# Looking up picked indices in the top-k routing stage with integer tags

### Which function is being tuned?

```python
q = (xb @ wq).reshape(TB, PK_HEADS, 2, PK_HALF)
s = jnp.einsum('thcd,hcnd->thcn', q, keys).astype(jnp.float32)
sv, si = lax.top_k(s, PK_TOPK)                       # 16 of 128, for each head and half
cand = (sv[:, :, 0, :, None] + sv[:, :, 1, None, :]).reshape(TB, PK_HEADS, PK_TOPK * PK_TOPK)
cidx = (si[:, :, 0, :, None] * PK_NKEYS + si[:, :, 1, None, :]).reshape(TB, PK_HEADS, PK_TOPK * PK_TOPK)
tv, ti = lax.top_k(cand, PK_TOPK)                    # 16 of 256, for each head
eidx = jnp.take_along_axis(cidx, ti, axis=-1).reshape(TB, PK_HEADS * PK_TOPK)
gate = jax.nn.softmax(tv, axis=-1).reshape(TB, PK_HEADS * PK_TOPK)
```

### What was edited?

A tag is 128 times a position. Each of the 16 indices of a head and half gets its position's tag by an exclusive or, which the index (below 128) leaves apart. A pick's position, shifted to the same place, is then put in by a second exclusive or over all 16: only the entry of that position loses its tag, and is the least of the 16. A minimum over the 16 gives the index. Both steps are on VectorE, and GpSimd only sums candidates.

```diff
--- before.py
+++ after.py
@@ -1710,11 +1710,11 @@
             stg = arena[:, 0:2 * P * TG].rearrange("p (s e t) -> p s e t", s=2, e=P)
             cands = [arena[:, a:a + 2048].rearrange("p (h n) -> p h n", h=PK_HEADS) for a in (10752, 12800, 14848)]
             rest = arena[:, W_AT:ARENA]
-            SIf = rest[:, 0:256].rearrange("p (h c n) -> p h c n", h=PK_HEADS, c=2)
+            tagged = rest[:, 0:256].bitcast(U32).rearrange("p (h c n) -> p h c n", h=PK_HEADS, c=2)
+            tags = rest[:, 768:768 + TOPK].bitcast(U32)
             TV = rest[:, 256:384].rearrange("p (h n) -> p h n", h=PK_HEADS)
             TI = rest[:, 384:512].bitcast(U32).rearrange("p (h n) -> p h n", h=PK_HEADS)
             TA = rest[:, 512:768].bitcast(U32).rearrange("p (c n) -> p c n", c=2)
-            TAf = rest[:, 768:1024].rearrange("p (c n) -> p c n", c=2)
             route = rest[:, 1024:1408].rearrange("p (k n) -> p k n", k=3)
             ex = rest[:, 1408:1536].rearrange("p (h n) -> p h n", h=PK_HEADS)
             sums = rest[:, 1536:1552]
@@ -1733,9 +1733,9 @@
             SPREAD = OCTS // (TILES - 1)
             tile_of = lambda o: o * OCT // P
             gathered = {3: (slice(0, P), gidx_a, ggate_a), 4: (slice(0, SAMP), gidx_b, ggate_b)}
-            with stage(nc, "v_steps", "cand_ready", "shifted", "exp_done", "eq_ready", "looked_up", "route_ready", "t_done", "t_out",
+            with stage(nc, "v_steps", "cand_ready", "shifted", "exp_done", "route_ready", "t_done", "t_out",
                        "onehots_ready", "b_ready", "g_done", "g_out", "g_saved0", "g_saved1", "b_picks", "b_halved") as (
-                    block, v_steps, cand_ready, shifted, exp_done, eq_ready, looked_up, route_ready, t_done, t_out,
+                    block, v_steps, cand_ready, shifted, exp_done, route_ready, t_done, t_out,
                     onehots_ready, b_ready, g_done, g_out, g_saved0, g_saved1, b_picks, b_halved):
                 g_saved = (g_saved0, g_saved1)
 
@@ -1744,7 +1744,8 @@
                     return range((n - 1) * SPREAD + first, (n - 1) * SPREAD + first + count) if n else ()
 
                 def lookup(n, c, r):
-                    return cands[n % 2 if c == 0 else 2][r]
+
+                    return cands[n % 2 if c == 0 else 2][r].bitcast(U32).rearrange("p h (j a) -> p h j a", a=TOPK)
 
                 @block.tensor
                 def _(pe):
@@ -1824,14 +1825,8 @@
                         pool.tensor_tensor(cands[n % 2][r].rearrange("p h (a b) -> p h a b", a=TOPK), bc(v[:, :, 0], 3, TOPK), bc(v[:, :, 1], 2, TOPK),
                                            ALU.add).then_inc(cand_ready, 1)
                     candidates(0)
-                    for n in range(TILES):
-                        r = slice(0, min(P, TOK - order[n] * P))
-                        if n + 1 < TILES:
-                            candidates(n + 1)
-                        for c in range(2):
-                            e = lookup(n, c, r).rearrange("p h (j a) -> p h j a", a=TOPK)
-                            pool.wait_ge(eq_ready, 2 * n + c + 1)
-                            pool.tensor_tensor(e, e, bc(SIf[r, :, c], 2, TOPK), ALU.mult).then_inc(looked_up, 1)
+                    for n in range(1, TILES):
+                        candidates(n)
 
                 @block.vector
                 def _(dve):
@@ -1845,11 +1840,12 @@
                                 dve.wait_ge(g_done, 2 * (o - NAB + 1))
                             dve.tensor_tensor(ABs[o % NAB], bc(bc(C("iota"), 1, OCT), 1, 2), bc(routeT[:, 0:2, o * OCT:(o + 1) * OCT], 3, P),
                                               ALU.is_equal).then_inc(onehots_ready, 1)
+                    st.link(dve.tensor_scalar(tags, C("iota")[:, 0:TOPK], float(PK_KEYS), None, ALU.mult))
                     for n, i in enumerate(order):
                         w = min(P, TOK - i * P)
                         r = slice(0, w)
                         src = cands[n % 2][r]
-                        st.did(dve.tensor_copy(SIf[r].rearrange("p h c n -> p (h c n)"), SI[r, i].rearrange("p c n -> p (c n)")))
+                        st.did(dve.tensor_tensor(tagged[r].rearrange("p h c n -> p (h c) n"), SI[r, i], bc(tags[r], 1, 2 * PK_HEADS), ALU.bitwise_xor))
                         dve.wait_ge(cand_ready, n + 1)
 
                         for m, step in enumerate((lambda h: dve.max(TV[r, h, 0:8], src[:, h]),
@@ -1865,20 +1861,19 @@
                         dve.tensor_tensor(ex[r], TV[r], TV[r, :, 0:1].broadcast_to([w, PK_HEADS, TOPK]), ALU.subtract).then_inc(shifted, 1)
                         onehots(n, 8, 1)
                         ti = TI[r].rearrange("p h n -> p (h n)")
-                        st.did(dve.tensor_scalar(TA[r, 0], ti, 4, None, ALU.logical_shift_right))
-                        st.did(dve.tensor_scalar(TA[r, 1], ti, 15, None, ALU.bitwise_and))
+                        st.did(dve.tensor_scalar(TA[r, 0], ti, 0xF0, 3, ALU.bitwise_and, ALU.logical_shift_left))
+                        st.did(dve.tensor_scalar(TA[r, 1], ti, 15, 7, ALU.bitwise_and, ALU.logical_shift_left))
                         st.settle()
-                        st.link(dve.tensor_copy(TAf[r], TA[r]))
                         for c in range(2):
                             onehots(n, 9 + c, 1)
-                            dve.tensor_tensor(lookup(n, c, r).rearrange("p h (j a) -> p (h j) a", a=TOPK), bc(C("iota")[r, 0:TOPK], 1, P),
-                                              bc(TAf[r, c], 2, TOPK), ALU.is_equal).then_inc(eq_ready, 1)
+                            st.did(dve.tensor_tensor(lookup(n, c, r), bc(tagged[r, :, c], 2, TOPK),
+                                                     bc(TA[r, c].rearrange("p (h j) -> p h j", h=PK_HEADS), 3, TOPK), ALU.bitwise_xor))
                         onehots(n, 11, 1)
                         if 1 <= n <= DT:
                             dve.wait_ge(t_out, n)
+                        st.settle()
                         for c in range(2):
-                            dve.wait_ge(looked_up, 2 * n + c + 1)
-                            st.did(dve.tensor_reduce(route[r, c], lookup(n, c, r).rearrange("p h (j a) -> p (h j) a", a=TOPK), AX.X, ALU.add))
+                            st.did(dve.tensor_reduce(route[r, c].rearrange("p (h j) -> p h j", h=PK_HEADS), lookup(n, c, r), AX.X, ALU.min))
                         dve.wait_ge(exp_done, n + 1)
                         st.link(dve.tensor_reduce(sums[r, 0:8], ex[r], AX.X, ALU.add))
                         st.link(dve.reciprocal(sums[r, 8:16], sums[r, 0:8]))
```

### What did one profiled run look like?

The page is one execution under the profiler, slowest core; times in us unless marked ns, Lnnn a source line. Parts: engine busy times, 40 slices in busy tenths (PEclk is TensorE's granted clock), DMA queues, the critical chain, the costliest instruction groups (busy, mean ns, idle before and its releaser), DMA issues. The chain is left out here.

```text
span 4928.9 us, 77796 instructions
## 1 busy us (share of the span) xinstructions
PE 3884.1 (79%) x29074; PEld 3547.1 (72%) x29074; DVE 3518.4 (71%) x5442; ACT 1761.3 (36%) x3508; POOL 2247.3 (46%) x1148
## 2 busy tenths in 40 slices
PE   6957384783469999999979664848744799999998
PEld 5945374783469999999969444837644799999997
DVE  2064644389979999999920646353899799999998
ACT  2131211225744444444321312112266344444443
POOL 2300020222268888888722000102232688888886
PEclk9976685897889999999989657859878899999999
DMA  3211000212489999999821200011034899999997
GB/s 107 69 36 55 1 12 11 79 35 64 107 285 339 342 337 346 337 344 337 302 77 53 67 24 2 12 38 60 27 85 103 319 341 342 340 343 337 344 337 270
DMA packets 474211, 870.87 MB, mean 177 GB/s; under 512 B 223073, under 2 KB 279201, under 8 KB 473089
## 3 DMA queue, kind: packets, MB, share of 16 engines
q1 hardware_dynamic: 363392, 465.13, 28.4%
q0 software_dynamic: 110592, 402.70, 22.4%
HBM read 805.56 MB, written 61.58 MB: 176 GB/s over the span
## 5 line engine op out<-in xcount | busy, mean ns | idle before, releaser
L2103 DVE SCALAR_TENSOR_TENSOR arena<-arena 128x1024 f32<-128x1024 f32 x384 | 1025.6, 2671 | 2.6 <-DMA arena<-u_rows,arena 2.6
L2029 POOL TENSOR_TENSOR u_split<-arena,u_split 128x1024 fp32r<-128x1024 f32 x256 | 684.9, 2676 | 114.5 <-ACT u_split L1976 111.8
L154 PE MATMUL ps<-x_split,u_split 128*128 128x384 f32 x2048 | 689.5, 337 | 54.9 <-POOL u_split L2029 54.9
L156 PE MATMUL ps<-x_split,u_split 128*128 128x384 f32 x2048 | 688.6, 336 | 0.0
L155 PE MATMUL ps<-x_split,u_split 128*128 128x384 f32 x2048 | 688.3, 336 | 0.0
L2022 POOL DMA_INDIRECT arena<-u_rows,arena x384 | 618.5, 1611 | 122.1 <-issue 64.5
L2073 PE MATMUL ps<-w_split,c_split 128*128 128x512 f32 x1536 | 600.1, 391 | 0.0
L2072 PE MATMUL ps<-w_split,c_split 128*128 128x512 f32 x1536 | 599.8, 390 | 0.0
L2071 PE MATMUL ps<-w_split,c_split 128*128 128x512 f32 x1536 | 597.4, 389 | 0.0
L2025 POOL DMA_INDIRECT arena<-pk_v,arena x384 | 465.1, 1211 | 165.1 <-DVE arena L2111 85.3
L2111 DVE SCALAR_TENSOR_TENSOR arena<-arena 128x1024 f32<-128x1024 f32 x384 | 484.1, 1286 | 8.2 <-DMA arena<-pk_v,arena 7.9
(11 more groups left out here) (367 smaller groups left out, 8504.9 us busy)
## 6 DMA issues: line engine op xcount, KB each, us to landing
arena<-pk_u SPq DMA_DIRECT2D x256, 512.0 KB, 4.5
arena<-pk_v SPq DMA_DIRECT2D x256, 512.0 KB, 7.0
g_scratch<-arena SPq DMA_DIRECT2D x24, 2048.0 KB, 11.3
arena<-g_scratch SPq DMA_DIRECT2D x128, 384.0 KB, 5.3
arena<-w_in SPq DMA_DIRECT2D x28, 1024.0 KB, 5.4
arena<-pk_wq SPq DMA_DIRECT2D x16, 1024.0 KB, 6.4
arena<-cache_k SPq DMA_DIRECT2D x32, 256.0 KB, 2.7
arena<-cache_v SPq DMA_DIRECT2D x32, 256.0 KB, 3.5
```

Of the source, the lines that this page charges most:

```text
L154: pe.matmul(out, lhi, rhi, start=(n == 0), stop=False)
L156: last = pe.matmul(out, llo, rhi, start=False, stop=(n == len(terms) - 1))
L2029: pool.tensor_tensor(us[:, e, 1], u_raw[:, e], us[:, e, 0].bitcast(F32), ALU.subtract).then_inc(u_ready, 1)
L2103: dve.scalar_tensor_tensor(ug[:, m], ug[:, m], 1.0, xt[:, member[m]], ALU.mult, ALU.mult, accum_out=hid[:, m:m + 1]).then_inc(dot_done, 1)
```

### How fast was the old version?

| | |
|---|---|
| median of 3 runs | 4923.58 us (4915.21 to 4934.86) |
| the profiled execution's own time | 4930.68 us |
| its span | 4928.9 us |
| TensorE busy | 3884.1 us (79%) |
| VectorE busy | 3518.4 us (71%) |
| GpSimd busy | 2247.3 us (46%) |
| ScalarE busy | 1761.3 us (36%) |
| mean granted TensorE clock | 0.877 of full speed |

### Faster or slower?

The kernel now needs 1.3% less time.

| | before | after |
|---|---|---|
| median of 4 runs | 4921.14 us (4915.21 to 4934.86) | 4866.16 us (4862.3 to 4868.56) |
| span of the profiled execution | 4928.9 us | 4863.4 us |
| routing stage, first layer | 285.5 us | 255.3 us |
| routing stage, second layer | 285.4 us | 255.3 us |

The kernel became faster: the ratio of the runs is 0.987, with a 95% interval of 0.9855 to 0.9885, which is 57 to 71 us. (It is not the quotient of the two medians, which is 0.989.) The medians differ by 55.0 us and the profiled spans by 65.5 us. The kernel before has one run more here than in its first table. Runs of one kernel differ by up to 20 us, so the lengths of the stages say more closely what the change gave.

The account below looks back on a forecast made before the run. VectorE was taken to bound the routing stage. Held compares 35 us, waits 26 us and conversions 3 us, less about 1 us for tagging and 3.5 us at the stage's start, net 60 us, giving 4864 us, range 4848 to 4886 us.

Parts of the forecast that it names:

- VectorE sets the pace of the stage: Routing stage: VectorE busy 52.60 of 55 us, ScalarE 41.03; what VectorE loses per token tile, the stage loses.
- A compare held from 2.28 to 6.62 us: Routing-stage compare starting during GpSimd's multiply loses 4.34 us, once in four of five tiles; 8 x 4.34 = 35 us.
- Waits of 26 us on the path: VectorE's sums wait for GpSimd's multiply: 30.9 us over both layers, less 2 x 2.2 for the last tile.
- The integer operations cost what the float ones cost: Routing lookup on VectorE: exclusive or and minimum over 2048 elements expected at the same 2.28 us as compare and sum.
- the way to the other side: Routing lookup: integer passes at half rate cost 91 us against 60 gained, time 4955 us; chance of slower 0.03.
- Tagging and tags held at the stage's start: Stage start: tagging may also be held behind GpSimd's second sum, 3.5 us per layer at even odds, counted as 3.5 us.
- The last tile's gain ends with its last one-hot: Last tile of each routing stage: its 2.2 us wait ends behind the last one-hot, off the path, so not counted.
- The net of 60 us: Both routing stages: gains of 35, 26 and 3 us less about 1 us of tagging and 3.5 us at the start.

### Why was the prediction right?

The main cause of the measured gain is that GpSimd no longer multiplies beside VectorE, the engine that sets the pace of the routing stage. With the multiply taken out of the old float form, whose compare became a minimum of the same length, the stage fell from 285.4 to 253.4 us, against 255.3 us with the change. With the multiply still running beside but its result not waited for, it fell to 275.4 us only. So of 32 us per layer, taken away in this order, 10 us were waits for the multiply and 22 us were VectorE instructions that stood still while it ran; the integer form gives back about 2 us.

Most steps of the prediction held. One term, the tagging at the start of the stage, was too small, and a gain at the end of the stage was not in the sum. The two nearly cancel, so that the total of 60 us came out as close as it did is partly luck.

- VectorE sets the pace of the stage: right. A saving on it arrived in full, and so did a cost. With the multiply as one more VectorE pass of 2.28 us, ten times per layer, the stage took 276.0 us against 253.4 us with no multiply at all.
- A compare held from 2.28 to 6.62 us, 4.34 us in four tiles per layer, 35 us in all: right in size, and in kind with one correction. A compare was held in three tiles only. In the tile of 64 tokens the second compare went ahead of the multiply in its 2.28 us, and the one-hot behind it was held and took 6.59 us; the loss is the same. After, all 20 of the exclusive-or passes lie between 2.276 and 2.292 us. Holding was worth more than that when the waits were removed first, 44 us: in the first tile of each layer a product of 128 elements then ran into the multiply and took 4.11 us instead of 0.29 us. The split between waits and holding thus depends on which goes first; their sum does not.
- Waits of 26 us on the path: right as part of the sum. Removed alone, with the holding left in, they gave 20 us. What the prediction did not say is why the multiply was late: in most tiles it took 6.5 us and not 4.5 us because a pass of VectorE held it, as the last section shows.
- The integer operations cost what the float ones cost: right. The exclusive or over 2048 elements takes 2.28 us as the compare did, and the minimum 2.28 us as the sum did, so the way to the other side (half rate, 4955 us) did not come. The Trainium skill, "DVE: scalar operands, raw-bit mode, write accounting and state across instructions", section "Raw-bit mode", calls exclusive or exact on the 32-bit lane, which is what the tags need; the traces here show its time and not its exactness.
- Tagging and tags held at the stage's start, taken at even odds with 3.5 us in all: this term was too small, and it is the step that missed. Tags and first tagging take 7.51 us where the first conversion took 3.80 us, in both layers, 7.4 us in all: the hold that was given even odds came, at 3.7 us per layer. With GpSimd's second candidate sum set behind the first tagging, the tagging took 0.43 us and the stage 252 us.
- The last tile's gain ends with its last one-hot: right, but the end came a little earlier than that, which the sum put at nothing. The stage ends 14.4 us after ScalarE's last copy before, and 14.3 us after it with the change. But from the end of the last one-hot to the end of that copy it took 6.95 us before and 5.2 us after. From 1368 to 1374 us before, the granted clock was 0.51, about its level of 1.2 GHz, after TensorE had stood idle for 6.33 us; from 1335 to 1340 us after, it was 1.00, the level of 2.4 GHz, and TensorE had stood idle for 1.66 us. The held-up one-hot is not the only way to the slower matmuls: without the multiply TensorE stood idle for 2.0 us there in both layers, and the same matmuls took 3.50 us in one and 2.05 us in the other. So this gain is measured, but these runs don't show that the change must bring it. These 1.7 us per layer, 3.5 us in all, about make up for what the tagging cost beyond the 3.5 us assumed.
- The net of 60 us: the two stages gave 60.3 us. The medians moved by 55.0 us and the profiled spans by 65.5 us; in the latter 4.8 us lie ahead of the first changed instruction. That the median before lay at 4921.14 us and not at the 4923.58 us from which the forecast was reckoned is spread of the runs.

The end of the first layer's stage, as ScalarE's wait for the last one-hot and TensorE's last 16 matmuls show it, before and then after:

```profile
1367.77 2.44 ACT L1789 ACTIVATE arena<-arena 128x128 f32<-128x128 f32 x8 [4.99 <-DVE arena L1846]
1370.27 3.78 PE L1769 MATMUL ps<-arena 128*128 128x128 f32 x16 [6.33 <-ACT arena L1789]
...
1334.68 2.44 ACT L1790 ACTIVATE arena<-arena 128x128 f32<-128x128 f32 x8 [0.32 <-DVE arena L1841]
1337.18 2.05 PE L1770 MATMUL ps<-arena 128*128 128x128 f32 x16 [1.66 <-ACT arena L1790]
```

What the integer tags are for: they don't run faster, they need one VectorE pass fewer. The full lookup in floats on VectorE alone took 20.7 us per layer more than the change and only 9.4 us less than before. Taking the multiply from GpSimd is worth the gain in full because the tags make the multiply unnecessary.

### What carries over to other kernels?

- Where VectorE sets the pace, an instruction given to GpSimd is not free: read the longest against the median duration of VectorE's two-input instructions (here 6.6 against 2.28 us) and look for what GpSimd runs at those times. A reduction with one input is a good neighbour for it (2.2 us each beside the multiply), a two-input pass is not, and GpSimd's instruction loses time to such a pass as well.
- Before moving GpSimd's work back to VectorE, count the passes that it adds. The plain move was worth 19 us over the two layers here; a form of the lookup that needs no third pass was worth 60 us.
- The order of two instructions can be worth more than the shorter one takes: 3.4 us per layer lay in whether GpSimd's sum of 3.7 us ran beside or behind a VectorE instruction of 0.4 us.

### What did the runs show of the hardware that was not expected?

The holding goes both ways. The prediction took GpSimd's multiply as one of 6.52 us and counted only what VectorE loses to it. But undisturbed a multiply over 2048 elements takes 4.50 us. From the timelines of the kernel before, first the first tile, then the second, then the tile of 64 tokens:

```profile
1125.83 2.29 DVE L1874 TENSOR_TENSOR arena<-cst,arena 128x2048 f32<-128x2048 f32 x1
1125.99 6.48 POOL L1834 TENSOR_TENSOR arena<-arena 128x2048 f32<-128x2048 f32 x1 [15.04 <-DVE arena L1874]
1132.43 4.50 POOL L1834 TENSOR_TENSOR arena<-arena 128x2048 f32<-128x2048 f32 x1
1132.50 2.29 DVE L1881 TENSOR_REDUCE arena<-arena 128x128 f32<-128x2048 f32 x1 [4.39 <-POOL arena L1834]
...
1188.83 2.28 DVE L1846 TENSOR_TENSOR arena<-cst,arena 128x2048 f32<-128x2048 f32 x1
1188.98 6.51 POOL L1834 TENSOR_TENSOR arena<-arena 128x2048 f32<-128x2048 f32 x1 [2.22 <-DVE arena L1874]
...
1297.18 2.28 DVE L1846 TENSOR_TENSOR arena<-cst,arena 128x2048 f32<-128x2048 f32 x1
1297.34 8.70 POOL L1834 TENSOR_TENSOR arena<-arena 64x2048 f32<-64x2048 f32 x1 [36.46 <-DVE arena L1874]
1299.38 2.28 DVE L1874 TENSOR_TENSOR arena<-cst,arena 64x2048 f32<-64x2048 f32 x1
1301.59 6.59 DVE L1846 TENSOR_TENSOR arena<-cst,arena 128x2048 f32<-128x2048 f32 x1
```

The first tile's second multiply, with only a reduction beside it, takes 4.50 us. A multiply that started 0.15 us after a two-input pass of VectorE, which then had 2.1 us to go, takes 6.5 us: it lost 2.0 us. In the tile of 64 tokens two such passes stood back to back, with 4.3 us to go, and the multiply took 8.70 us, which is 4.2 us more. So either engine can be the one that waits, and it loses nearly all that the other has left. In most tiles the one that started second waited. The compare at 1299.38 us is the exception: it started while the multiply was still kept out, and went ahead of it; in the other tiles the multiply went ahead of the second compare. Why the order turned in the tile of 64 tokens, in both layers, these runs don't show. Times on GpSimd are rough, but these repeat within 0.05 us in the second layer.

This also explains most of VectorE's wait of 2.2 us in the later tiles. The second multiply ended 2.2 us after VectorE was ready for its result, and 2.0 us of that is what the one-hot set ahead of it had cost it. By this estimate a one-hot put somewhere else would have left a wait of some 0.2 us; no run here tries it.

The tag instruction has one input of 16 elements and took 3.67 us beside GpSimd's first sum of 3.66 us, in both layers and in both kernels that have it. That is the length of the sum, as with the tagging; but no run here moves the first sum away from it, so its own length is not shown. So a single input does not make every VectorE instruction safe: the reductions were never held, while the first conversion took 3.80 us beside that sum against 0.29 us in later tiles.
